# Two recurrence levels as half-size products, and sample rows turned in column groups, in a fused decoder layer

## What was changed

For levels 5 and 6 (blocks of 64 and 128 tokens) the decayed queries and keys are written packed: the first halves of all blocks in columns 0 to 127 of `z`, the second halves in columns 128 to 255. One 128x128 product per head then serves both chunks (8 products in place of 16, over two banks in place of four). VectorE copies the valid squares into the scores, four copies per bank at level 5 and two at level 6, with no mask. In the batches that are turned to token-major, the four products of the sample rows become ordinary matmuls against the identity that write to four column groups of bank 6 (rows 0, 32, 64, 96), and VectorE takes them out with four copies of 8x128. In the last of those stages bn_stats reads the copied rows. The last batch of the residual keeps its old form.

```diff
+        def packed(h, side):
+            if h < 32:
+                return halves(z, h, side)
+            return z[:, :, P * side:P * side + P].rearrange("p k (b x) -> p k b x", x=h)
...
-            for lv in range(7):
+            for lv in range(5):
                 h = 1 << lv
                 pool.affine_select(out=mask[:, 1 + lv, :], ...
...
-                for tt in range(3):
-                    m = P if tt < 2 else NS
+                for tt in range(2):
                     for j in range(4):
-                        mm = pe.transpose(psum[4 + tt][0:m, P * j:P * (j + 1)], src[:, 4 * batch + j, P * tt:P * tt + m], ident[:, :])
+                        mm = pe.transpose(psum[4 + tt][:, P * j:P * (j + 1)], src[:, 4 * batch + j, P * tt:P * tt + P], ident[:, :])
                     mm.then_inc(done, 1)
+                for j in range(4):
+                    mm = pe.matmul(psum[6][32 * j:32 * j + NS, 0:P], src[:, 4 * batch + j, 2 * P:2 * P + NS], ident[:, :], start=True, stop=True)
+                mm.then_inc(done, 1)
...
-                if lv == 7:
+                if lv >= 5:
                     for h in range(H):
                         if h % 4 == 0:
-                            pe.wait_ge(lvl_cp, 4 * 7 + h // 4 + 1)
+                            pe.wait_ge(lvl_cp, 4 * lv + 2 * (h // 4) + (1 if lv == 5 else 2))
                         mm = pe.matmul(psum[4 + h // 4][:, P * (h % 4):P * (h % 4 + 1)], z[:, h, 0:P], z[:, h, P:2 * P], start=True, stop=True)
...
-                act.activation(halves(z, h, 1), halves(pcum, h, 1), ACT.Exp).then_inc(lvl_exp, 1)
-                act.activation(halves(z, h, 0), halves(scum, h, 0), ACT.Exp).then_inc(lvl_exp, 1)
+                act.activation(packed(h, 1), halves(pcum, h, 1), ACT.Exp).then_inc(lvl_exp, 1)
+                act.activation(packed(h, 0), halves(scum, h, 0), ACT.Exp).then_inc(lvl_exp, 1)
...
+                if lv >= 5:
+                    x = 1 << lv
+                    for r in range(2):
+                        dve.wait_ge(lvl_mm, 4 * (lv + 1) + 2 * r + 2)
+                        for n in range(P // x):
+                            tt, first = divmod(2 * x * n, P)
+                            ins = dve.tensor_copy(sc[first:first + x, 4 * r:4 * r + 4, tt, first + x:first + 2 * x],
+                                                  psum[4 + r][x * n:x * n + x, :].rearrange("p (h t) -> p h t", t=P)[:, :, x * n:x * n + x])
+                        ins.then_inc(lvl_cp, 2)
...
+                dve.wait_ge(h_tr, 3 * batch + 3)
+                rows = x1[0:NS, 2, 512 * batch:512 * batch + 512]
+                for j in range(4):
+                    ins = dve.tensor_copy(in_four(rows)[:, :, 32 * j:32 * j + 32], by_four(psum[6][32 * j:32 * j + NS, 0:P]))
+                ins.then_inc(h_ev, 1)
+                dve.wait_ge(h_ev, 3 * batch + 3)
+                dve.bn_stats(stat[0:NS, 2, batch, :], rows)
```

More of the change, by code:

```diff
@@ L631, in level @@
                     pe.wait_ge(lvl_z, lv + 1)
-                if lv == 7:
+                if lv >= 5:
                     for h in range(H):
                         if h % 4 == 0:
-                            pe.wait_ge(lvl_cp, 4 * 7 + h // 4 + 1)
+                            pe.wait_ge(lvl_cp, 4 * lv + 2 * (h // 4) + (1 if lv == 5 else 2))
                         mm = pe.matmul(psum[4 + h // 4][:, P * (h % 4):P * (h % 4 + 1)], z[:, h, 0:P], z[:, h, P:2 * P], start=True, stop=True)
                         if h % 4 == 3:
-                            mm.then_inc(lvl_mm, 1)
+                            mm.then_inc(lvl_mm, 1 if lv == 7 else 2)
                     return
@@ L656, in v_transposes @@
                 pe.wait_ge(lvl_cp, 4 * (3 if batch == 0 else 4))
-                for tt in range(3):
-                    m = P if tt < 2 else NS
+                for tt in range(2):
                     for j in range(4):
-                        mm = pe.transpose(psum[4 + tt][0:m, P * j:P * (j + 1)], vi[:, 4 * batch + j, P * tt:P * tt + m], ident[:, :])
+                        mm = pe.transpose(psum[4 + tt][:, P * j:P * (j + 1)], vi[:, 4 * batch + j, P * tt:P * tt + P], ident[:, :])
                     mm.then_inc(v_tr, 1)
+                for j in range(4):
+                    mm = pe.matmul(psum[6][32 * j:32 * j + NS, 0:P], vi[:, 4 * batch + j, 2 * P:2 * P + NS], ident[:, :], start=True, stop=True)
+                mm.then_inc(v_tr, 1)
             def side(n):
@@ L818, in to_tm @@
                     for j in js:
-                        mm = pe.transpose(psum[4 + tt][0:m, P * j:P * (j + 1)], xt[:, 4 * batch + j, P * tt:P * tt + m], ident[:, :])
+                        if tt == 2 and batch < 3:
+                            mm = pe.matmul(psum[6][32 * j:32 * j + NS, 0:P], xt[:, 4 * batch + j, 2 * P:2 * P + NS], ident[:, :], start=True, stop=True)
+                        else:
+                            mm = pe.transpose(psum[4 + tt][0:m, P * j:P * (j + 1)], xt[:, 4 * batch + j, P * tt:P * tt + m], ident[:, :])
                     if done:
@@ L1276, in evac_tm @@
             def evac_tm(tr, ev, dst, batch):
-                for tt in range(3):
-                    m = P if tt < 2 else NS
+                for tt in range(2):
                     dve.wait_ge(tr, 3 * batch + tt + 1)
-                    dve.tensor_copy(dst[0:m, tt, 512 * batch:512 * batch + 512], psum[4 + tt][0:m, :]).then_inc(ev, 1)
+                    dve.tensor_copy(dst[:, tt, 512 * batch:512 * batch + 512], psum[4 + tt][:, :]).then_inc(ev, 1)
+                dve.wait_ge(tr, 3 * batch + 3)
+                for j in range(4):
+                    at_col = 512 * batch + P * j
+                    ins = dve.tensor_copy(dst[0:NS, 2, at_col:at_col + P], psum[6][32 * j:32 * j + NS, 0:P])
+                ins.then_inc(ev, 1)
             def copies(lv):
@@ L1287, in copies @@
                         dve.tensor_copy(scx[:, 4 * r:4 * r + 4, :], psum[4 + r][:, :].rearrange("p (h t) -> p h t", t=P)).then_inc(lvl_cp, 1)
+                    return
+                if lv >= 5:
[7 more added lines that the diff above has]
+                        ins.then_inc(lvl_cp, 2)
+                    dve.wait_ge(lvl_cp, 4 * (lv + 2))
                     return
@@ L1299, in decay @@
                 dve.wait_ge(lvl_exp, 2 * lv + 2)
-                dve.tensor_tensor(halves(z, h, 1), halves(z, h, 1), halves(qf, h, 1), ALU.mult)
-                dve.tensor_tensor(halves(z, h, 0), halves(z, h, 0), halves(kf, h, 0), ALU.mult).then_inc(lvl_z, 1)
+                dve.tensor_tensor(packed(h, 1), packed(h, 1), halves(qf, h, 1), ALU.mult)
+                dve.tensor_tensor(packed(h, 0), packed(h, 0), halves(kf, h, 0), ALU.mult).then_inc(lvl_z, 1)
                 lo_to(n + 4)
@@ L1461, in h_tm @@
             def h_tm(batch):
-                for tt in range(3):
-                    m = P if tt < 2 else NS
+                for tt in range(2):
                     dve.wait_ge(h_tr, 3 * batch + tt + 1)
-                    dve.bn_stats(stat[0:m, tt, batch, :], psum[4 + tt][0:m, :])
-                    dve.tensor_copy(in_four(x1[0:m, tt, 512 * batch:512 * batch + 512]), by_four(psum[4 + tt][0:m, :])).then_inc(h_ev, 1)
+                    dve.bn_stats(stat[:, tt, batch, :], psum[4 + tt][:, :])
+                    dve.tensor_copy(in_four(x1[:, tt, 512 * batch:512 * batch + 512]), by_four(psum[4 + tt][:, :])).then_inc(h_ev, 1)
+                dve.wait_ge(h_tr, 3 * batch + 3)
+                rows = x1[0:NS, 2, 512 * batch:512 * batch + 512]
+                for j in range(4):
+                    ins = dve.tensor_copy(in_four(rows)[:, :, 32 * j:32 * j + 32], by_four(psum[6][32 * j:32 * j + NS, 0:P]))
+                ins.then_inc(h_ev, 1)
+                dve.wait_ge(h_ev, 3 * batch + 3)
+                dve.bn_stats(stat[0:NS, 2, batch, :], rows)
             def last_stats(half):
```

## The program it belongs to

```
diff = gc[:, :, :, None, :] - gc[:, :, None, :, :]
decay = jnp.where(causal, jnp.exp(jnp.where(causal, diff, 0.0)), 0.0)
scores = jnp.einsum('bhtd,bhsd,bhtsd->bhts', qc, kc, decay)
o = einsum('bhts,bhsv->bhtv', scores, vc) + einsum('bhtd,bhdv->bhtv', qc * exp(gc), S)
...
v = layer_norm(jax.nn.gelu(v_pre), ln_g, ln_b)
x = layer_norm(ALPHA * x + merged @ w_o, ln1_g, ln1_b)
```

## The kernel as it stood

| what | value |
|---|---|
| time, median of 3 runs | 1690.29 us |
| the profiled execution's own time, and its span | 1685.43 us, 1683.7 us |
| TensorE matmul busy | 1590.7 us (94%), 10374 instructions |
| VectorE busy, ScalarE busy | 687.0 us (41%), 387.0 us (23%) |
| chain that ended last, by engine | PE 74%, DMA 22%, DVE 2% |
| DMA rate in the last 22 of 40 slices, but the last two | 427 to 429 GB/s |
| DMA rate in the three slices ahead of them | 284 to 385 GB/s |
| granted TensorE clock, mean | 0.995 |
| masked copy of a level's bank (line 1291), 128x512 | 744 ns, 32 times |
| copy of sample rows out of a bank (line 1280), 8x512 | 668 ns, 4 times |

### One profiled run, no edit

How to read it: one execution, slowest core, us unless ns; L and a number is a source line. 1 busy time by engine, 2 the same in 40 slices (tenths; PEclk the granted TensorE clock), 3 DMA queues, 4 the chain that set the end, 5 groups by cost and what they waited for, 6 DMA issues and landing times.

```text
span 1683.7 us, 23718 instructions
## 1 busy us (share of the span) xinstructions
PE 1590.7 (94%) x10374; PEld 1070.4 (64%) x10374; DVE 687.0 (41%) x991; ACT 387.0 (23%) x398; POOL 43.6 (3%) x79
## 2 busy tenths in 40 slices
PE   8999999999999999999999988998898899889985
PEld 8999999999999999983533523434234234225322
DVE  6547678648585575554511110121021111103606
ACT  6444555523354332330000000000000000000000
POOL 2000000012000000000000000000000000000000
PEclk9999999999999999999999999999999999999998
DMA  8675465579656759979999999999999999999996
GB/s 254 187 213 164 137 189 162 151 203 329 195 162 179 232 180 306 285 284 385 429 428 427 427 428 429 429 429 428 428 429 429 429 428 429 428 429 428 428 415 216
DMA packets 252719, 545.86 MB, mean 324 GB/s; under 512 B 6080, under 2 KB 219152, under 8 KB 228320
## 3 DMA queue, kind: packets, MB, share of 16 engines
q1 hardware_dynamic: 245888, 527.06, 82.9%
q0 software_dynamic: 4640, 15.47, 2.9%
q10 hardware_dynamic: 2112, 2.16, 0.4%
HBM read 537.73 MB, written 6.95 MB: 323 GB/s over the span
## 4 chain that ended last, share of the span: by engine, by line
PE 74%; DMA 22%; DVE 2%; issue 0%; ACT 0%; DVEq 0%; ACTq 0%
PE bank L608 12%; PE bank L609 12%; PE bank L961 12%; PE bank L610 12%; DMA ring_low<-wu 10%; PE bank L893 10%; DMA ring_high<-wu 9%; PE bank L867 5%; PE bank L1015 3%; PE bank L651 2%; DMA ring_high<-wd 1%; DMA ring_low<-w_in 1%; DMA reg_uv<-x_t 1%; PE bank L979 0%; PE bank L1009 0%
## 5 line engine op out<-in xcount | busy, mean ns | idle before, releaser
L610 PE MATMUL bank<-x_hi,w_lo 128*128 128x264 f32 x1216 | 344.3, 283 | 0.0
L608 PE MATMUL bank<-x_hi,w_hi 128*128 128x264 f32 x1200 | 343.4, 286 | 0.1
L609 PE MATMUL bank<-x_lo,w_hi 128*128 128x264 f32 x1200 | 340.0, 283 | 0.0
L1236 DVE TENSOR_TENSOR w_lo<-ring_low,w_hi 128x2048 fp32r<-128x2048 f32 x107 | 244.8, 2289 | 153.1 <-ACT w_hi L1068 152.6
L893 PE MATMUL bank<-ring_low,reg_pk 128*64 128x512 f32 x1008 | 225.4, 595 | 34.7 <-DMA ring_low<-wu 28.5
L893 PE MATMUL bank<-ring_high,reg_pk 128*64 128x512 f32 x1024 | 228.2, 595 | 26.0 <-DMA ring_high<-wu 26.0
L1068 ACT CAST w_hi<-ring_low 128x2048 fp32r<-128x2048 f32 x107 | 203.6, 1903 | 138.5 <-PE bank L610 87.2
L610 PEld LDWEIGHTS bank<-x_hi,w_lo 128*128 128x128 f32 x1216 | 228.0, 187 | 0.0
L608 PEld LDWEIGHTS bank<-x_hi,w_hi 128*128 128x128 f32 x1200 | 226.1, 188 | 1.2 <-issue 0.8
L609 PEld LDWEIGHTS bank<-x_lo,w_hi 128*128 128x128 f32 x1200 | 226.2, 189 | 0.1
L893 PEld LDWEIGHTS bank<-ring_low,reg_pk 128*64 128x64 f32 x1008 | 69.4, 137 | 186.3 <-issue 125.7
(11 more groups left out here) (337 smaller groups left out, 1727.8 us busy)
## 6 DMA issues: line engine op xcount, KB each, us to landing
ring_low<-w_in SPq DMA_DIRECT2D x76, 1024.0 KB, 5.8
ring_high<-wg SPq DMA_DIRECT2D x34, 2048.0 KB, 35.3
ring_low<-wu SPq DMA_DIRECT2D x33, 2048.0 KB, 27.9
ring_high<-wd SPq DMA_DIRECT2D x32, 2048.0 KB, 33.2
ring_low<-wd SPq DMA_DIRECT2D x31, 2048.0 KB, 31.3
ring_low<-wg SPq DMA_DIRECT2D x30, 2048.0 KB, 35.3
ring_high<-wu SPq DMA_DIRECT2D x30, 2048.0 KB, 26.8
ring_low<-wo SPq DMA_DIRECT2D x16, 1024.0 KB, 6.7
```

Source lines behind the costliest of these rows:

```text
L608: pe.matmul(out, hi[k], of_hi[:, k, :], start=(k == 0), stop=False)
L609: pe.matmul(out, hi[k], of_lo[:, k, :], start=False, stop=False)
L610: mm = pe.matmul(out, lo[k], of_hi[:, k, :], start=False, stop=(k == kk - 1))
L1236: dve.tensor_tensor(lo_of(q), raw_of(q), hi_of(q).bitcast(F32), ALU.subtract).then_inc(lo_ready, 1)
```

## Expected

The prediction took TensorE's own time to set the pace between 140 and 735 us, with slack on VectorE. Its terms summed as 1690.3 - 3.6 (levels) + 0.3 (sample rows) = 1687.0 us, range 1684.3 to 1690.3 us.

## On the chip

The edit hardly moved the run time (-0.18%).

The changed kernel takes 1687.38 us (median of 12 runs, 1685.89 to 1688.89); the kernel before, run beside it, 1690.73 us (12 runs, 1687.49 to 1691.67). The ratio is 0.9982, with a 95% interval of 0.9975 to 0.999. That is 3.0 us by the ratio and 3.35 us by the medians: a small gain, clear of the noise, just inside 0.2%.

The account below looks back on a forecast made before the run.

Parts of the forecast that it names:

- The levels: Levels 5 and 6 on TensorE: each falls from 3.57 to 1.78 us, so two save 3.6 us.
- The turns: Sample rows in column groups, seven batches: no gain, a cost between nothing and 0.8 us, taken as 0.3 us.
- the estimate of the new form: Four sample-row products in column groups, eight instructions with 128 columns: 0.45 to 0.6 us with the switch.
- the price of the four old turns: Old sample-row turns in a batch: twelve turns take 1.46 us, so four take 0.49 us.
- What lies behind: Expert loads after the change: requested by finished tiles, so a start 3.3 us earlier is an end 3.3 us earlier.
- The route to the other side: VectorE's longer copies and state loads near 380 us return the gain, switching costs 0.6 us per batch: 1694.0 us; slower, chance 0.08.

## Review

### Why the prediction was right, and where one term was off

**The main cause.** The gain is TensorE's time for sixteen f32 products that the two levels no longer make. Where the change acts, from 100 to 740 us, TensorE's listed waits add up to 1.1 us before and 1.2 us after, so what it is spared arrives at the end. With the levels changed alone the kernel took 1686.32 us beside 1690.34 us, and the stretch from the products of level 0 to those of the recurrence's final state was 3.58 us shorter; with the eight products of each level issued twice, and every other engine's work as in the changed kernel, it took 1690.92 us and that stretch was 3.57 us longer than in the changed kernel. VectorE's eight masked copies of 744 ns and two masks are gone as well. That relief was worth nothing measurable: with it kept and the products doubled, the stretch took 219.80 us, the same as in the kernel that has only the new sample rows, with all the old copies and masks.

**The levels.** The prediction read 3.57 us for a level in the old form and 1.78 us for the last level, already in the new form, and forecast 3.6 us for two. Measured 3.58 us. The new form's price stood in the old profile as a row of its own.

**The turns.** The prediction saw no gain in turning the sample rows in column groups and took 0.3 us of cost in the seven batches, between nothing and 0.8 us. The direction held; the size was 0.6 to 0.7 us, 0.09 us a batch: 1.53 us against 1.44 us from the first transpose to the second product of the next tile. Take from both the eight full transposes, 0.87 us, and one usual step of 0.12 us: 0.54 us is left for the new form, switches included, and 0.45 us for the four old transposes. So the estimate of the new form, 0.45 to 0.6 us, held. The term that was off is the price of the four old turns, taken as a third of a twelve-transpose row of 1.46 us, 0.49 us. That row, of a residual batch, holds some 0.15 us that are not the transposes' own: the same twelve take 1.31 us in the batches of i and v, and the eight that are left take 1.03 us in a residual batch and 0.87 us elsewhere. A third of 1.31 us is 0.44 us. The 0.05 us, seven times, are what the forecast of 0.3 us lacked.

Two things nearly cancel in a batch. Column groups do work: the eight instructions of the sample rows take 0.97 us up to the next tile without groups and 0.33 us with them, 2.9 times less. Inside the groups the eight come to about 0.24 us, first to last start 0.13 us and one usual step, where the four transposes took 0.44 us: 0.20 us saved. But three steps around them are longer: 0.20 us into them and 0.20 us out of them, where transposes stand 0.11 us apart, and 0.23 us to the second product of the tile, where 0.12 us is usual: 0.29 us lost. The same three steps stand around the sample products when they are made without groups. The four transposes of 8 columns had none of them, nor have the full-width f32 products of the levels, behind which the next tile's first two products follow after 0.03 us and 0.21 us, as behind the old transposes. So the longer steps go with ordinary products that have 8 columns of weights; why is not shown.

Without groups the form alone would lose: a transpose of f32 data is one instruction, an ordinary f32 product two, and each of them costs 0.11 us. The Trainium skill, "TensorE: Matmul & The Clock Gate", section "Measured speedup vs the span model", gives 2.38 times for three column tiles with 512 columns; the trace shows a gain of that kind, 2.9 times for four groups with 128 columns. The Trainium skill, "TensorEngine Tiling (Array Packing)", section "Restrictions", says that column tiling rules out the transpose mode for f32 input, which would explain why the groups come with ordinary products; no run here shows it, and transposes in column groups were not tried.

**What lies behind.** The prediction had the loads of the experts move with TensorE, so that all of the gain would arrive. The whole-kernel times agree: 3.0 to 3.35 us, with an interval of 1.7 to 4.2 us, and TensorE's saving by the trace is 3.58 us for the levels less 0.6 to 0.7 us for the turns, 2.9 to 3.0 us. No loss on the way through the experts is seen, though one of a microsecond would lie within the interval. Single executions hide this, by clock and start-up differences as large as the change.

**The sum.** Forecast 1690.3 - 3.6 + 0.3 = 1687.0 us; measured 1687.38 us. The kernel before took 1690.73 us beside it, so the fair comparison is the gain: 3.3 us forecast, 3.0 to 3.35 us measured. That the two agree so closely is partly luck, as the trace gives 2.9 to 3.0 us. The chances were nearly level between faster by over 0.2% and within it, for a sum that lay on the edge; at 0.18% the time fell within. The route to the other side let the whole gain be given back and asked for 0.6 us more in each batch for the switch, which adds up to 1690.3 + 4.2 = 1694.5 us and not the 1694.0 us that it named. The longer steps of the switch did come, 0.29 us of them, but the groups paid for 0.20 us. TensorE's wait near 385 us, the other part of that route, was listed at 0.4 us before and 0.3 us after.

### What to carry to other kernels

Look in the profile for the row that already has the new form; its time is a good price. Price a small instruction by the distance between starts inside its own group, and read the same row in more than one stage: twelve transposes stood at 1.46 us in one stage and at 1.31 us in another. Then price the edges apart, up to the second instruction behind the group, since the first can start early and hide a longer step. Here the edges decided: the groups saved 0.20 us a batch and the steps in and out cost 0.29 us. And packing work into column groups pays against the same instruction without groups, which is not the instruction that it replaces if the old one was a transpose.

### What the runs showed of the hardware

- **The start-up varies by more than the change.** The level-0 products began between 136.87 and 140.84 us in six profiled executions, with no difference in the program ahead of them but the masks. It goes with TensorE's wait for the first low parts, listed as 3.1, 4.7, 3.8, 5.5, 4.3 and 4.2 us (the kernel before; changed; with the two levels changed alone; with the new sample rows alone; with the levels' products issued twice; with the sample rows as ordinary products without groups), and with the clock behind it. In the execution with the longest wait, that with the new sample rows alone (us; busy and instructions by engine; clock, DMA share, GB/s):

```profile
12.00:16.00 4.00, 3.45 (x16) 3.48 (x17) 3.27 (x5) 2.70 (x5) 0.00 (x0) 0.50 1.07 367
16.00:30.00 14.00, 14.00 (x108) 14.00 (x108) 11.23 (x13) 10.41 (x12) 0.00 (x0) 0.92 0.77 210
```

  The granted clock of 0.50 is the lower of the two levels, 1.2 GHz, and 16 instructions were under way where the full clock had 32. Why the wait varied is not shown.

- **A second fall of the clock, worth 1.6 us, comes or stays away at the first gather.** The same 48 instructions on the chain of the changed kernel and then of the kernel with the two levels changed alone (start us, length us):

```profile
743.23 5.62 PE bank L880 x48
```

```profile
741.73 7.25 PE bank L873 x48
```

  In the second the granted clock from 743 to 760 us was 0.90, in the first 1.00. Ahead of the gather TensorE does the same in both, 40 instructions in 4.73 us and then twelve small ones for the router; why the clock fell in one of them is not shown. This helped to hide the gain of the levels alone in its own profile: its gather began 1.75 us earlier than in the kernel before (743.48 us) and its first 48 instructions ended only 0.12 us earlier. The fall came in the execution with the products issued twice as well.

- **One wait near 385 us costs between nothing and 1.1 us.** From the state's products to the second column-group products TensorE took 30.42 us in the execution with the new sample rows alone, with no wait, and 31.54 us in that with the levels changed alone, with a wait listed at 0.6 us; the listed wait is shorter than what it costs. It goes with the landing of one weight tile, 12.42 us in the mildest execution that shows it and 13.14 us in the worst.

- **Ordinary f32 products with 8 columns of weights are entered and left by longer steps.** In the trace of the kernel without groups the steps are 0.20 us in, 0.20 us out and 0.23 us to the second instruction behind, where 0.11, 0.11 and 0.12 us are usual; the changed kernel shows the same. Transposes with 8 columns of weights, and f32 products with 128, show none of it.
